# Four pieces of work take other places in the order of a two-block transformer kernel on one core

## The diff under test

1. Recurrence: the first of the next chunk's four products (`u`, first half of the tokens) comes ahead of this chunk's gate matmuls, for chunks 0 to 2; so three products of each chunk from 1 on are left behind the gates of the chunk before.
2. Cross attention: VectorE's part of a product with the values (its low words) becomes a unit of its own, two steps later; ScalarE's and TensorE's part stay.
3. MLP input: the unit that splits the sums of blocks for the second pair of panels (the first made by blocks) comes ahead of `feature_sums` and of the second half of the first pair.
4. Output: the last two tiles, 6 and 7, are finished one by one, not as a group of two.

```diff
+AHEAD_RG = 1
...
     for i in range(4):
-        for g in range(2 if i else 0):
-            for h in range(HALVES):
-                rg(i, g, first[g], h)
+        for g, h in [(g, h) for g in range(2) for h in range(HALVES)][AHEAD_RG:] if i else ():
+            rg(i, g, first[g], h)
...
         k.unit("ahead", used=first[0])
+        for h in range(AHEAD_RG if i < 3 else 0):
+            rg(i + 1, 0, first[0], h)
         for z in range(2):
...
+    def c_weighed(i, u):
+        k.unit("c_weighed", i, u, 2 * i + u // NT, u // 4 % 2)
...
                 c_weigh(i, u - 5)
             elif u == 1 and i:
                 c_weigh(i - 1, 2 * NT - 4)
+            if u % 4 == 3 and u > 4:
+                c_weighed(i, u - 7)
+            elif u == 3 and i:
+                c_weighed(i - 1, 2 * NT - 4)
...
     c_weigh(CROSS // 2 - 1, 2 * NT - 4)
+    c_weighed(CROSS // 2 - 1, 2 * NT - 4)
...
     k.unit("in_split", 1)
+    k.unit("in_split_sums", 1)
     k.unit("feature_sums", 1)
     for i in range(2):
         whole(i, 1)
     k.unit("squared_whole")
-    k.unit("in_split_sums", 1)
...
-    for tiles in ((4, 5), (6, 7)):
+    for tiles in ((4, 5), (6,), (7,)):
         for h in range(HALVES):
             k.unit("mlp_last", h, tiles, outs[-2:], used=outs[-1][4][1])
         norm_start(k, "norm_final", tiles)
...
-    def c_weigh(i, u0, head, hf):                  # VectorE's program
+    def c_weighed(i, u0, head, hf):
         v.wait_ge(*v.filled("c_weigh", i, u0))
```

More of the change, by code:

```diff
@@ L2974, in vector_program @@
                rg_params=rg_params, rg_in=rg_in, rglru=rglru, angles=angles, masks=masks, score=score, weigh=weigh, merge=merge,
-               merged=merged, out_turn=out_turn, c_score=c_score, c_finish=c_finish, c_turn=c_turn, c_weigh=c_weigh,
+               merged=merged, out_turn=out_turn, c_score=c_score, c_finish=c_finish, c_turn=c_turn, c_weighed=c_weighed,
                feature_sums=feature_sums, squared_whole=squared_whole, mlp_pair=mlp_pair, mlp_out=mlp_out,
```

## What the kernel has to compute

```python
def second_block(x, mem, positions, ...):
    xn = rmsnorm(h, norm_mix_g)
    q, k, v, u, y = jnp.split(xn @ w_in, ...)            # 512 columns each
    attn = dilated_mixture_attention(rope(q), rope(k), v)
    uc = centred_depthwise_conv(u, conv_w, conv_b)       # 4 taps
    rec = bidirectional_rglru(uc, a_w, a_b, x_w, x_b, lam) * jax.nn.gelu(y)
    h = h + jnp.concatenate([attn, rec], axis=-1) @ w_out
    h = h + memory_cross_attention(rmsnorm(h), rmsnorm(mem), w_cq, w_ck, w_cv, w_co)
    hid = jnp.square(jax.nn.relu(rmsnorm(h) @ w_mlp_in)) # 1024 -> 4096
    h = h + hid @ w_mlp_out                              # 4096 -> 1024
    return rmsnorm(h, norm_final_g)

def bidirectional_rglru(u, ...):                         # per direction z
    r, i = sigmoid(u @ a_w + a_b), sigmoid(u @ x_w + x_b)    # blocks of 64
    a = exp(-8 * r * softplus(-lam)); b = sqrt(1 - a * a) * (i * u)
    scan h_t = a_t * h_(t-1) + b_t, forward and backward; sum of both

def memory_cross_attention(xn, memn, wq, wk, wv, wo):    # 4 heads of 128, 256 memory tokens
    p = softmax((xn @ wq) @ (memn @ wk).T / sqrt(128))
    return (p @ (memn @ wv)) @ wo
```

## Where the time went without the edit

| what | value |
|---|---|
| time, median of 3 runs | 2891.52 us (2886.35 to 2897.11) |
| profiled execution: own time, span | 2898.15 us, 2896.9 us |
| mean granted TensorE clock | 0.984 |
| busy: PE, PEld, DVE, ACT, POOL | 95%, 74%, 58%, 37%, 29% |
| chain that ended last: PE, DVE, ACT, issue, DMA, POOL | 81%, 9%, 5%, 2%, 2%, 1% |

### Its profile

How to read it: one execution, slowest core, us unless ns; L and a number is a source line. 1 busy time by engine, 2 the same in 40 slices (tenths; PEclk the granted TensorE clock), 3 DMA queues, 4 the chain that set the end, 5 groups by cost and what they waited for, 6 DMA issues and landing times.

```text
span 2896.9 us, 32821 instructions
## 1 busy us (share of the span) xinstructions
PE 2762.5 (95%) x12960; PEld 2154.1 (74%) x12960; DVE 1686.1 (58%) x2404; ACT 1085.9 (37%) x1618; POOL 841.9 (29%) x483
## 2 busy tenths in 40 slices
PE   6999989999998999999999999999989999999998
PEld 2686567775557888878886678787757788888887
DVE  7546645554677888873645656776446644432333
ACT  1336532223124444443325630665456322232332
POOL 2432112222225333422210214210012877622221
PEclk9999999999999999999999999999999999999999
DMA  7211022223352222246334122013212333364442
GB/s 256 95 37 30 0 80 66 66 66 130 110 182 66 80 87 73 87 138 225 134 128 138 30 66 75 26 51 100 83 37 95 110 105 110 109 235 147 150 167 105
DMA packets 248199, 295.30 MB, mean 102 GB/s; under 512 B 19415, under 2 KB 150895, under 8 KB 248047
## 3 DMA queue, kind: packets, MB, share of 16 engines
q1 hardware_dynamic: 246416, 288.81, 30.3%
q10 hardware_dynamic: 1631, 4.40, 0.4%
HBM read 240.44 MB, written 50.59 MB: 100 GB/s over the span
## 4 chain that ended last, share of the span: by engine, by line
PE 81%; DVE 9%; ACT 5%; issue 2%; DMA 2%; POOL 1%; ACTq 0%; DVEq 0%; SPq 0%; POOLq 0%
PE bank L1466 64%; PE bank L1845 2%; PE bank L1614 1%; PE bank L1573 1%; PE bank L1628 1%; PE bank L1829 1%; PE bank L1459 1%; PE bank L1797 1%; PE bank L1579 1%; DMA panel<-in_w_ada 1%; PE bank L1816 1%; DVE mixed L2225 1%; DVE uc L2690 1%; PE bank L1864 0%; PE bank L1559 0%
## 5 line engine op out<-in xcount | busy, mean ns | idle before, releaser
L1466 PE MATMUL bank<-ft_hi,panel_lo 128*128 128x512 f32 x932 | 320.3, 393 | 0.1
L1466 PE MATMUL bank<-ft,panel 128*128 128x512 f32 x416 | 202.7, 608 | 2.3 <-ACT sq_inv L3277 0.9
L1466 PEld LDWEIGHTS bank<-ft_hi,panel_lo 128*128 128x128 f32 x932 | 176.1, 189 | 37.7 <-issue 1.2
L1466 PE MATMUL bank<-panelm_hi,panelm_hi 128*128 128x512 f32 x512 | 199.5, 390 | 1.7 <-POOL panel_lo L3626 1.7
L2923 DVE TENSOR_TENSOR mlp_y<-mlp_y,bank 128x512 f32<-128x512 f32 x105 | 72.1, 687 | 130.1 <-ACT mlp_y L3570 74.5
L2524 DVE SCALAR_TENSOR_TENSOR pair_conv<-ffn_in,ffn_taps,pair_conv 128x1024 f32<-128x1024 f32 x76 | 117.0, 1540 | 43.1 <-ACT pair_conv L3409 25.0
L1974 DVE TENSOR_TENSOR panel_lo<-panel,panelm_hi 128x1024 fp32r<-128x1024 f32 x40 | 63.8, 1598 | 127.1 <-ACT panelm_hi L3035 127.0
L3721 POOL TENSOR_TENSOR ltm_vnew<-lt,masks 128x512 f32<-128x512 f32 x48 | 64.9, 1360 | 249.5 <-PE bank L1614 145.8
L1466 PE MATMUL bank<-panel_dn,panel_dn 128*128 128x512 f32 x336 | 130.9, 390 | 2.1 <-POOL panel_lo L3626 2.1
L3035 ACT ACTIVATE panelm_hi<-panel 128x1024 fp32r<-128x1024 f32 x60 | 63.5, 1061 | 169.6 <-PE bank L1466 90.3
L1466 PE MATMUL bank<-panel_lo,panelm_hi 128*128 128x512 f32 x320 | 124.6, 389 | 0.0
(11 more groups left out here) (606 smaller groups left out, 7736.3 us busy)
## 6 DMA issues: line engine op xcount, KB each, us to landing
panel<-in_w_in SPq DMA_DIRECT2D x52, 512.0 KB, 3.8
panel<-in_w_ada SPq DMA_DIRECT2D x48, 512.0 KB, 4.5
panel<-in_ffn_w_up SPq DMA_DIRECT2D x44, 512.0 KB, 4.4
panel<-in_w_mlp_out SPq DMA_DIRECT2D x40, 512.0 KB, 4.5
panel<-hid SPq DMA_DIRECT2D x34, 512.0 KB, 5.7
panel<-in_w_mlp_in SPq DMA_DIRECT2D x32, 512.0 KB, 4.4
hid<-mlp_y SPq DMA_DIRECT2D x60, 256.0 KB, 2.0
panel<-in_ffn_w_down SPq DMA_DIRECT2D x28, 512.0 KB, 4.3
```

Of the source, the lines that this page charges most:

```text
L1466: m = te.matmul(ps, a, b, start=(start and j == 0), stop=(stop and j == len(pairs) - 1))
```

## Expected

TensorE was taken to bound the kernel nearly everywhere, level in the recurrence with a loop through ScalarE and VectorE (30.4 us a turn). Terms: 20 - 6 - 6 + 1.6 = 9.6 us more, giving 2902 us, range 2889 to 2916.

## Timing with the edit

Slower: a run takes 0.68% more time than it did.

The changed kernel took 2912.15 us (median of 6 runs, 2909.97 to 2914.6) against 2892.44 us of the kernel before (6 runs): 19.7 us more, ratio 1.0068, 95% interval 1.0054 to 1.0081. The profiled execution took 2909.97 us, its span is 2908.7 us.

A forecast was written before the change was run, and what follows sets the result against it.

The forecast's parts named there:

- Its rival: Recurrence: the loop takes up the extra product in two of three turns, one 6.7 us paid, gains in full: about 2883 us.
- The loop: Recurrence, gates to next gates: low words (1.2 us) and product (5.5) add 6.7 us per chunk, 20 us for three.
- a little more: Whole kernel: the loss is perhaps a little above the summed 9.6 us where idle stretches lower the clock; no separate size.
- Cross attention: VectorE no longer waits for each value product before the next score's minimum; 6 of TensorE's 10.1 us waits gained.
- The split of the sums: MLP input: the early split of the sums removes nearly all of a 6.2 us TensorE wait, gaining 6 us.
- The last tiles: Output end: tile 6's deviation and final precede tile 7's sums on VectorE; two serial rounds end about 1.6 us later.

## Afterwards

### Why the prediction was right, and which terms were off

The main cause of the measured outcome is the recurrence part. With it undone and the other three kept the kernel took 2888.3 us, and put alone into the kernel before it took 2918.1, 24.6 us above that kernel's 2893.5. Together these differences, 24.6 less 5.2, make 19.4 of the 19.7 us measured. In that part the product that was put ahead of the gates waits for low words that VectorE makes only behind the taps, and so stands with its whole time in the loop that leads from one chunk's gates to the next's: the stretch from the end of the first taps to the end of the last gates went from 100.9 to 125.1 us.

The prediction was 2902 us, slower by 10, in a range of 2889 to 2916; 2912.15 was measured, 19.7 us slower. So the direction and the cause were right, and the size was half of what came. The range reached from a small gain to 25 us of loss, so that the time lies in it says little; and the prediction held a change within 0.5% for likelier (0.54) than the loss of over 0.5% that came (0.38). Its rival, by which the loop takes up the extra product in two of three turns, did not come about: all three products stood in the loop.

- **The loop (said: 6.7 us more for three chunks, 20 in all; measured: 24.2).** The prediction was that the product put ahead of the gates needs low words that VectorE makes only behind the taps, so that low words, product and gates line up behind each other. They do: from the end of the taps at 1582.82 to the first gates at 1589.76 it is 6.9 us, where it was 0.1. With these low words made before the taps, and nothing else changed, the stretch fell from 125.1 to 112.3 us and the kernel took 2900.0 us, so about half of the loss comes from this one place in VectorE's order. The mis-sized term is the product in the second and third turn: 5.5 us was taken, 7.36 and 8.09 were measured, because TensorE idled ahead of it (8.1 and 8.8 us) and then ran at a mean granted clock of 0.76 and 0.69. The prediction named this as "a little more"; it is some 4 of the 24 us. Term by term, the three low words are 3.5 us, the three products 21.2, and the four gate stages 0.3 less than before: the last one, after 7.0 us of idle, took 9.29 us in place of 7.13, but the third one 6.88 in place of 8.85.
- **Cross attention (said: 6 of the 10.1 us that TensorE waited for the scores; measured: about 6).** VectorE waited 17.0 us for ScalarE's high words before, 2.2 us after; TensorE's wait for the scores fell from 10.1 to 5.1 us, and that for the turned weights (`p_tc`) from 1.8 to 0.7. The stage and what lies ahead of it got 7.2 us shorter with the recurrence part and 5.9 us without it.
- **The split of the sums (said: 6; measured: nothing). This is the step that failed.** The stretch that holds the MLP took 641.6 us, against 641.8 before and 640.9 with the recurrence part alone. TensorE's 6.2 us wait for the low words of the sums went, as said; 3.8 and 2.1 us of new waits came. For GpSimd now makes these low words, and right behind them the sums of the next pair, at the very time when VectorE finishes the feature sums and makes their low words: the last feature sum took 3.32 us in place of 1.22 and the four low words 14.28 in place of 8.90. Counted from the last low word of the features, VectorE was done 7.5 us later, and ScalarE's next split and first eviction came 5.4 us later. With GpSimd's next sums held back until VectorE's low words were made, three of the four took 2.28 us again and that stretch was 3.1 us shorter; the last feature sum stayed at 3.33 us and the first low word at 4.38. So about half of the missing 6 us comes from what the freed engine does next; the other half, as far as the rows go, from the moved work itself, which now runs beside VectorE's, but no run took that away. The prediction looked at the wait and at neither of the two. The Trainium skill ("SBUF — State Buffer", section "Who interferes with whom") states that a VectorE instruction with two SBUF inputs contends with a GpSimd instruction that reads SBUF; this trace agrees, 3.4 us against 2.28 for the same operation of VectorE.
- **The last tiles (said: 1.6 lost; measured: 1.2).** The second tile's sums stand behind the first one's deviation and `final` on VectorE, so the two rounds are serial.

The sum of the prediction came out nearer to no change than the chip did because two errors pointed the same way: a gain that wasn't there (6), and a loss without its clock (4). One thing stays open: how much of what the kernel with low words before the taps still loses (11 us in the stretch) is clock and how much is order; no run took only one of them away. An estimate from its rows: its two slow products, 8.62 and 7.35 us against 5.5 at full clock, are 5 of the 11.

### What to carry to other kernels

A filler put in front of an instruction that waits is free only if its own inputs are there so early that it also ends before the wait does; with the low words made just ahead of the taps the product still cost 11 us in the stretch. Look up on which engine its last input is made, and what stands ahead of it in that engine's order. If the wait closes a loop over several engines, the filler's whole time enters the loop, and at the clock that TensorE is granted after idling (here 0.64 to 0.77 on average). And when a wait is removed from one engine, ask beside whom the moved work runs now, and what the engine that was behind it will do earlier.

### What the runs showed of the hardware

- VectorE and GpSimd slow each other in operations with two inputs from SBUF. A 128x2048 subtraction took 2.28 us with GpSimd idle and 3.38 with GpSimd busy; a 128x1024 product 1.21 and 3.35; GpSimd's 128x512 sums 1.3 to 1.7 and 3.2 to 3.4. Moving the low words of the recurrence's panels to GpSimd, which is only 29% busy, lengthened VectorE's operations in the loop by about 4 us in each of two turns.
- An idle stretch of TensorE costs again when it ends. 24 matmuls took 7.36 and 8.09 us after 8.1 and 8.8 us of idle, and 8.62 and 7.35 after 3.4 and 4.1 (mean granted clock 0.76, 0.69, 0.64, 0.77), against 5.74 after 1.3 us (1.00). Sixteen gate matmuls took 8.85 us after 2.2 us of idle and 8.6 to 10.1 after 5.7 to 7.0 (0.70 to 0.83), against 7.15 after 1.5 us (1.00). The longer idle was not always the dearer one.
